# First queries, u and the u and z gates computed as 13 pairs by seven products ahead of attention

## The diff under test

The first two queries, all of u, zg (the gate of u) and z (the gate of attention) are taken out of the attention stage. They are computed as 13 pairs of chunks between the key and value stage and the first head. A pair takes seven products of 8 matmuls each, 56 in place of 64, with two sets of four PSUM banks in turn. ScalarE saves two products, VectorE forms the sums of the weights of the next pair and the sums of the products; three sums and two differences of x are formed once. The mixing of group g follows in the pair after its u, in two halves, both in the bank that also serves the pair's product 6; that product comes sixth in `PAIR_ORDER`. The three sums of x are stored to memory and loaded again for the gate stage. The other queries and ten of the memory chunks (qc 0 to 5, zc 0 to 3) now lie between the score tiles of the heads (`FILL`), and six memory chunks stay for the memory heads. The scores of the blocks come earlier in each head. In the last block the key groups precede the value groups, so that x can be loaded back sooner.

```diff
-TURN_1, TURN_0, BLOCKS = 8, 20, 28
+TURN_1, TURN_0 = 8, 20
+BLOCKS, TURN_SEL = 5, 13
+UZ = lambda g: (("zg", g), ("u", g))
+ZZ = lambda h: (("z", h), ("z", h + 1))
+PAIRS = [(("q", 0), ("q", 1)), UZ(0), ZZ(0), UZ(1), UZ(2), ZZ(2), UZ(3), UZ(4), ZZ(4), UZ(5), UZ(6), UZ(7), ZZ(6)]
+PAIR_ORDER = (1, 2, 0, 3, 4, 6, 5)
+LASTP = len(PAIRS) - 1
+PAIR_OF = {name: n for n, pair in enumerate(PAIRS) for name in pair}
+MIX_IN = {PAIR_OF["u", g] + 1: g for g in range(8)}
+FILL = [(("q", 2), ("qc", 0)), (("q", 3), ("qc", 1)), (("q", 4), ("qc", 2)), (("q", 5), ("qc", 3)),
+        (("q", 6), ("zc", 0)), (("q", 7), ("zc", 1)), (("qc", 4), ("zc", 2)), (("qc", 5), ("zc", 3))]
+LATE_CHUNKS = [("qc", 6), ("qc", 7), ("zc", 4), ("zc", 5), ("zc", 6), ("zc", 7)]
...
+        x12p = R_MG[:, 8 * KB + 32 * VW:8 * KB + 32 * VW + 4096].rearrange("p (k t) -> p k t", k=8)
+        x21p = R_MG[:, 4096:8192].rearrange("p (k t) -> p k t", k=8)
+        xs_in = [R_Y[:, 0:4096], R_Y[:, 4096:8192], P(68, 4096)]
+        xs_at = [t.rearrange("p (k t) -> p k t", k=8) for t in xs_in]
+        pw_0, pw_1, pw_odd, pw_even = R_Y[:, 8192:15360], R_Y[:, 17408:24576], P(0, 7168), P(40, 7168)
+        pw = [(pw_0 if n == 0 else pw_1 if n == 1 else (pw_even, pw_odd)[n % 2]).rearrange("p (m k n) -> p m k n", m=7, k=8) for n in range(len(PAIRS))]
...
-        for bl in range(1, 6):
+        for bl in range(1, 5):
             GROUPS += [(bl, "k", 0), (bl, "k", 1), (bl, "v", 0), (bl, "k", 2), (bl, "k", 3), (bl, "v", 1)]
+        GROUPS += [(5, "k", 0), (5, "k", 1), (5, "k", 2), (5, "k", 3), (5, "v", 0), (5, "v", 1)]
...
+            for n in range(len(PAIRS)):
+                if n < 4:
+                    e.wait_ge(pe_s, (29, 33, 35, 35)[n], 6)
+                    if n == 2:
+                        e.wait_ge(dve_s, 35, "22")
+                else:
+                    e.wait_ge(pe_p, n - 2, 5)
+                for f, (name, c) in enumerate(PAIRS[n]):
+                    s = l_pw(n, f)
+                    h.dma_start(out=pw[n][:, 2 * f:2 * f + 2, :, :].rearrange("p m k n -> p (m k) n"), in_=wA[rows_of[name] + c]).then_inc(s.handle, s.up("pair", n, by=16))
...
+            e.wait_ge(pe_p, 0, 5)
+            h.dma_start(out=R_Y[:, 8192:16384], in_=vn_s).then_inc(st_vn.handle, st_vn.up("back", by=16))
+            for i in range(3):
+                e.wait_ge(dve_xs, i)
+            h.dma_start(out=xs_s[:, 0:8192], in_=R_Y[:, 0:8192]).then_inc(st_xs.handle, st_xs.up("a", by=16))
+            h.dma_start(out=xs_s[:, 8192:12288], in_=xs_in[2]).then_inc(st_xs.handle, st_xs.up(by=16))
...
+            def pair_product(n, m):
+                b0 = 4 * (n % 2)
+                bank, w, moving = [(0, 4, xs_at[0]), (1, 0, xs_at[1]), (2, 3, xs_at[2]), (1, 1, x22), (2, 2, x11), (0, 6, x12p), (3, 5, x21p)][m]
+                if m == 0:
+                    e.wait_ge(dve_xs, 0)
+                    e.wait_ge(dve_pw, n, 0)
+                    banks.take(e, (b0,), ("p", n, "a"), (dve_p, n, "11"))
+                elif m == 1:
+                    e.wait_ge(dve_xs, 1)
+                    e.wait_ge(l_pw(n, 0), "pair", n)
+                    banks.take(e, (b0 + 1,), ("p", n, "b"), (dve_p, n, "b-w"))
+                elif m == 2:
+                    e.wait_ge(dve_xs, 2)
+                    e.wait_ge(l_pw(n, 1), "pair", n)
+                    banks.take(e, (b0 + 2,), ("p", n, "c"), (dve_p, n, "c+s"))
+                elif m == 3:
+                    e.wait_ge(act_p, n, "s2")
+                    e.wait_ge(dve_pw, n, 2)
+                elif m == 4:
+                    e.wait_ge(dve_p, n, "w")
+                    e.wait_ge(dve_pw, n, 3)
+                elif m == 5:
+                    e.wait_ge(act_p, n, "s1")
+                    e.wait_ge(dve_xp, 0)
+                    e.wait_ge(dve_pw, n, 1)
+                else:
+                    e.wait_ge(dve_xp, 1)
+                    e.wait_ge(dve_pw, n, 1)
+                    banks.take(e, (b0 + 3,), ("p", n, "d"), (dve_p, n, "22"))
+                for kc in range(8):
+                    if m in (3, 4):
+                        for j in ((2, 3) if m == 3 else (0, 1)):
+                            e.wait_ge(l_xr[j])
+                    i = h.matmul(PS[b0 + bank][:, :], lhsT=pw[n][:, w, kc, :], rhs=moving[:, kc, :], start=kc == 0 and m not in (3, 4, 5), stop=kc == 7, skip_group_check=m in (3, 4, 5))
+                i.then_inc(pe_p.handle, pe_p.up(n, m))
+            for n in range(len(PAIRS)):
+                last = (4 * (n % 2) + 3,)
+                if n in MIX_IN:
+                    e.wait_ge(st_vn, "back")
+                    mix(last, MIX_IN[n], 0)
+                if n == 3:
+                    transpose_sel(last, 0)
+                for m in PAIR_ORDER:
+                    pair_product(n, m)
+                    if m == 3 and n in MIX_IN:
+                        mix(last, MIX_IN[n], 1)
+                    if m == 3 and n == 1:
+                        block_scores(last, 0)
...
+                early, late = FILL[hd]
                 for ui in range(NU):
                     score(hd, ui)
                     spread((3,), *early, 0, SIDE_0, ui)
@@ -835,6 +903,8 @@
                     spread((3,), *late, 0, SIDE_2, ui)
                     if ui == BLOCKS and nxt < 8:
                         block_scores(SCORES, nxt)
+                    if ui == TURN_SEL and nxt < 8:
+                        transpose_sel(SCORES, nxt)
                     for done in PV_AT.get(ui, ()):
                         pv(hd, done)
                     if ui == TURN_1 and hd >= 1:
@@ -844,14 +914,6 @@
                 for n in range(LAG):
                     proj(SCORES, *late, 1, range(4 * n, 4 * n + 4))
                     pv(hd, NU - LAG + n)
-                if nxt < 8:
-                    transpose_sel(SCORES, nxt)
-                    proj(SCORES, "u", nxt, 0)
-                    mix(SCORES, nxt)
-                    proj(SCORES, "u", nxt, 1)
-                    proj(SCORES, "z", nxt, 0)
-                    proj(SCORES, "z", nxt, 1)
...
+            proj(SIDE, "qc", 6, 0)
+            turn_out(SIDE, 7, 1)
+            proj(SIDE, "qc", 6, 1)
+            side = [(name, c, half) for name, c in LATE_CHUNKS[1:] for half in range(2)]
             for hc in range(4):
-                c = 2 * hc + 2
-                side = [("qc", c), ("qc", c + 1), ("zc", c), ("zc", c + 1)] if hc < 3 else []
                 for half in range(2):
                     for mt in range(2):
                         score_c(hc, half, mt)
-                        if hc < 3:
-                            proj(SIDE, *side[half], mt)
+                        if hc < 3 and side:
+                            proj(SIDE, *side.pop(0))
...
+            for n in range(len(PAIRS)):
+                b0 = 4 * (n % 2)
+                e.wait_ge(pe_p, n, 1)
+                if n:
+                    e.wait_ge(dve_p, n - 1, "b-w")
+                else:
+                    e.wait_ge(dve_s, 35, "22")
+                h.copy(out=t_b, in_=PS[b0 + 1][:, :]).then_inc(act_p.handle, act_p.up(n, "s2"))
+                if n:
+                    pair_summed(n - 1)
+                e.wait_ge(pe_p, n, 0)
+                if n >= 2:
+                    e.wait_ge(act_p, n - 1, "22")
+                elif n:
+                    e.wait_ge(dve_p, 0, "22")
+                h.copy(out=t_a, in_=PS[b0][:, :]).then_inc(act_p.handle, act_p.up(n, "s1"))
+                e.wait_ge(pe_p, n, 3)
+                pair_tile(n, 0, 1, PS[b0 + 1][:, :], "21")
+                e.wait_ge(pe_p, n, 4)
+                pair_tile(n, 1, 0, PS[b0 + 2][:, :], "12")
+            pair_summed(LASTP)
...
+            def sum_own(k0, k1):
+                ks = slice(k0, k1)
+                if k0:
+                    e.wait_ge(pe_s, 31, 6)
+                    e.wait_ge(pe_proj, "mv", 7, 1)
+                for j in ((1, 3) if k0 else (0, 2)):
+                    e.wait_ge(l_xr[j])
+                for i, (a, b) in enumerate(((x11, x22), (x21, x22), (x11, x12))):
+                    h.tensor_tensor(out=xs_at[i][:, ks], in0=a[:, ks], in1=b[:, ks], op=ALU.add).then_inc(dve_xs.handle, dve_xs.up(i, k1) if k0 else dve_xs.up(i))
+            def sum_pw(n):
+                w = pw[n]
+                for f in range(2):
+                    e.wait_ge(l_pw(n, f), "pair", n)
+                h.tensor_tensor(out=w[:, 4], in0=w[:, 0], in1=w[:, 3], op=ALU.add).then_inc(dve_pw.handle, dve_pw.up(n, 0))
+                h.tensor_tensor(out=w[:, 5:7], in0=w[:, 0:2], in1=w[:, 2:4], op=ALU.add).then_inc(dve_pw.handle, dve_pw.up(n, 1))
+                e.wait_ge(dve_pw, n, 1)
+                h.tensor_tensor(out=w[:, 1], in0=w[:, 1], in1=w[:, 0], op=ALU.subtract).then_inc(dve_pw.handle, dve_pw.up(n, 2))
+                h.tensor_tensor(out=w[:, 2], in0=w[:, 2], in1=w[:, 3], op=ALU.subtract).then_inc(dve_pw.handle, dve_pw.up(n, 3))
...
+            def mixed(g, hb):
+                cs = slice(hb * 512, (hb + 1) * 512)
```

(206 more changed lines are left out.)

219 lines of the change are left out of this document (96 added, 123 removed).

## The program it belongs to

```python
proj = x @ w_in
q_a, k_a, v_a, z_a, u_g, v_g, z_g, q_c, z_c, g_logit = jnp.split(proj, split_at, axis=-1)
# A: 8 heads of 128, key blocks of 256: the own block (causal) and the 3 past blocks with the best q . mean(k)
y_a = _moba_attention(q_a, k_a, v_a) * jax.nn.silu(z_a)
# B: gelu(u) * (tril(w_s[g]) @ layer_norm(gelu(v)) + b_s), chunks of 128 positions, 8 groups g
y_g = _spatial_gating(u_g, v_g, w_s, b_s, ln_v_g, ln_v_b) * jax.nn.silu(z_g)
# C: 4 heads of 256 over 256 memory tokens
y_c = _memory_attention(q_c, mem_k, mem_v) * jax.nn.silu(z_c)
gates = jax.nn.sigmoid(g_logit).reshape(b, s, 3, d)
merged = gates[:, :, 0] * (y_a @ w_branch_attn) + gates[:, :, 1] * (y_g @ w_branch_sgu) + gates[:, :, 2] * (y_c @ w_branch_mem)
x = _layer_norm(DN_ALPHA * x + merged @ w_out, ln_g, ln_b)    # x: (2, 4096, 2048)
```

## The kernel as it stood

| what | value |
|---|---|
| time, median of 3 runs | 1600.74 us |
| span of the profiled execution, slowest core (2) | 1598.7 us |
| spans of the 8 cores | 1583.9 to 1598.7 us |
| TensorE matmul busy | 1559.9 us, 98% |
| VectorE busy | 930.7 us, 58% |
| ScalarE busy | 483.4 us, 30% |
| GpSimd busy | 118.1 us, 7% |
| share of TensorE in the chain that ended last | 92% |
| mean granted TensorE clock, core 2 | 0.990 |

### Its profile

One profiled execution on the slowest core, in us unless ns is written; L12 is line 12 of the kernel. 1 busy time (PEld: TensorE's weight loads), 2 busy tenths in 40 slices (PEclk: granted clock), 3 DMA queues, 4 the chain that ended last, 5 costly groups with the idle time before them and its releaser, 6 DMA issues.

```text
span 1598.7 us, 26201 instructions; the slowest of 8 cores (1583.9 to 1598.7 us)
## 1 busy us (share of the span) xinstructions
PE 1559.9 (98%) x9128; PEld 833.8 (52%) x9128; DVE 930.7 (58%) x1695; ACT 483.4 (30%) x870; POOL 118.1 (7%) x227
## 2 busy tenths in 40 slices
PE   7999989999999899999999999999999999999997
PEld 3444567666666466655555544444444444444443
DVE  2875674444554255555555445776565566665388
ACT  2210122222223267766666522221111111111000
POOL 3100000000000000000000010001111111110000
PEclk9999999999999999999999999999999999999999
DMA  9997947999886945566665264244454445557722
GB/s 135 178 171 196 197 89 116 150 157 130 147 144 184 216 127 130 151 167 157 164 166 115 41 106 66 42 90 80 85 87 80 80 79 81 88 90 231 261 106 106
DMA packets 81071, 207.28 MB, mean 130 GB/s; under 512 B 9904, under 2 KB 41392, under 8 KB 74416
## 3 DMA queue, kind: packets, MB, share of 16 engines
q0 software_dynamic: 32112, 110.18, 44.0%
q1 hardware_dynamic: 42304, 89.14, 17.8%
q10 hardware_dynamic: 6528, 6.29, 1.4%
HBM read 283.77 MB, written 40.37 MB: 203 GB/s over the span
## 4 chain that ended last, share of the span: by engine, by line
PE 92%; DMA 3%; DVE 2%; issue 1%; another core or an unknown queue 1%; ACT 0%; POOL 0%; SPq 0%; DVEq 0%; ACTq 0%; POOLq 0%
PE ps L667 20%; PE ps L911 18%; PE ps L950 10%; PE ps L744 8%; PE ps L747 8%; PE ps L959 6%; PE ps L807 4%; PE ps L785 4%; PE ps L643 3%; PE ps L651 3%; PE ps L633 2%; PE ps L705 2%; PE ps L625 1%; DMA R_Y<-xc 1%; DMA R_MG<-wBvg 1%
## 5 line engine op out<-in xcount | busy, mean ns | idle before, releaser
L667 PE MATMUL ps<-R_XT,R_P 128*128 128x512 bf16 x1440 | 366.3, 380 | 0.6 <-ACT R_P L1011 0.6
L667 PEld LDWEIGHTS ps<-R_XT,R_P 128*128 128x128 bf16 x1440 | 137.9, 98 | 129.1 <-issue 0.9
L1092 ACT ACTIVATE R_P<-ps 128x512 bf16<-128x512 f32 (+2 forms) x320 | 169.0, 557 | 34.4 <-PE ps L785 26.1
L911 PE MATMUL ps<-R_XT,R_P 128*128 128x512 bf16 x768 | 169.8, 379 | 0.3 <-issue 0.3
L950 PE MATMUL ps<-R_Y,R_P 128*128 128x512 bf16 x736 | 162.6, 379 | 0.0
L1469 DVE TENSOR_TENSOR R_P<-R_P 128x512 bf16<-128x512 bf16 (+2 forms) x336 | 114.0, 371 | 36.0 <-ACT R_P L1092 29.6
L911 PE MATMUL ps<-R_P 128*128 128x512 bf16 x576 | 128.6, 379 | 0.4 <-ACT R_MG L1011 0.4
L911 PEld LDWEIGHTS ps<-R_XT,R_P 128*128 128x128 bf16 x768 | 75.1, 98 | 91.1 <-issue 0.8
L807 PEld LDWEIGHTS ps<-R_MG,R_P 128*128 128x128 bf16 x1152 | 89.9, 99 | 61.9 <-issue 7.3
L807 PE MATMUL ps<-R_MG,R_P 128*128 128x129 bf16 x1152 | 115.7, 221 | 4.1 <-DMA R_MG<-v_scr 4.1
L950 PEld LDWEIGHTS ps<-R_Y,R_P 128*128 128x128 bf16 x736 | 72.0, 98 | 86.8
(11 more groups left out here) (196 smaller groups left out, 2084.4 us busy)
## 6 DMA issues: line engine op xcount, KB each, us to landing
R_P<-wA POOLq DMA_DIRECT2D x94, 512.0 KB, 7.0
R_P<-wbr POOLq DMA_DIRECT2D x46, 256.0 KB, 5.7
R_MG<-v_scr SPq DMA_DIRECT2D x8, 1056.0 KB, 13.3
wo_scr<-wo POOLq DMA_DIRECT2D x16, 512.0 KB, 10.7
R_MG<-kT_scr SPq DMA_DIRECT2D x8, 1024.0 KB, 12.9
v_scr<-R_P SPq DMA_DIRECT2D x12, 528.0 KB, 8.1
R_Y<-xc POOLq DMA_DIRECT2D x3, 2048.0 KB, 19.9
R_P<-xc POOLq DMA_DIRECT2D x3, 2048.0 KB, 22.2
```

The source lines that it names most:

```text
L667: i = h.matmul(PS[bank_of[name]][:, :], lhsT=ws[sl][:, kc, :], rhs=xT[:, kc, half * 512:(half + 1) * 512], start=kc == 0, stop=kc == 15)
L911: i = h.matmul(PS[bank][:, :], lhsT=gw[n % 2][:, w, kc, :], rhs=moving[:, kc, :], start=kc == 0 and m not in (3, 4, 5), stop=kc == 7, skip ...
L1092: h.activation(out=pT[k % NP][:, 0:w], in_=PS[banks.of("s", hd, ui)][:, 0:w], func=AF.Exp, scale=SCALE_A).then_inc(act_exp.handle, act_exp ...
```

## Timing with the edit

Run time went up by 3.5%.

| | before | after |
|---|---|---|
| time, median | 1600.53 us (4 runs) | 1657.63 us (4 runs) |
| ratio, 95% interval | 1 | 1.0353 [1.0331, 1.0375] |
| span of the profiled execution | 1598.7 us | 1654.3 us |
| PE busy | 1559.9 us | 1559.9 us |

Slower by some 56 us, outside the range.

The account below looks back on a forecast made before the run. The prediction took TensorE to set the pace between 440 and 980 us. A gain of 31 us, less 27 us of bank waits and 4 us of others, came to about nothing: 1602 us, range 1585 to 1617 us.

Parts of the forecast that it names:

- 104 matmuls fewer, worth 23 us, and 8 us from the wait for the first head's values and the half clock behind it: Pairs and first head: 832 matmuls become 728, saving 23 us; a 4.1 us wait and some 4 us after it go.
- A wait for the bank in nine pairs, 3 us each, 27 us: Eight mixing pairs and the first block scores' pair: TensorE waits 3 us each for VectorE to free the bank, 27 us.
- Nothing for the clock behind these waits: After the nine bank waits in the pairs: the forecast added no time for half clock beyond its 27 us of waiting.
- 4 us for the rest: Where the normed v comes back and where the memory heads run out of chunks: a few more waits, say 4 us.
- Slower, 1620 us, if the weights land late: Pairs: weights landing later than 7 us in lengthen nine waits by 2 us each, 1620 us; slower by over 0.2%: 0.37.

## Looking back

### Why the prediction was wrong

The prediction was 1602 us, no change, in a range of 1585 to 1617 us; measured were 1657.63 us against 1600.53.

**The main cause.** In eight of the 13 pairs the second half of a mixing sits in the bank of product 6, and VectorE adds its bias only after it has formed the weight sums of the next pair and two sums of products. (The last pair has no next one and waits 2.2 us; the longest wait is 8.2 us.) TensorE waits there 37.0 us in all, 3.1 us more for the block scores in the same manner, and runs at half clock behind it, that is at 1.2 in place of 2.4 GHz. With the bias moved ahead of these sums, and nothing else but the first block scores, the kernel took 1609.94 us: that order made 46.6 of the 56 us.

**The account** from the first query to the first branch product, in us: less work for TensorE at full clock, 505.4 to 485.0, 20.4 off; half clock, 485.0 to 507.0, 22.0 on; idle time, 6.2 to 63.4, 57.2 on. Together 58.8 on. The 485.0 us are what the same matmuls took at a granted clock of 1.00, in the run with the bias first and the memory chunks spread. The forecast's sum was nothing; its four misses below are 6.5, 13.1, 22.0 and 17.2 us.

- *104 matmuls fewer, worth 23 us, and 8 us from the wait for the first head's values and the half clock behind it.* Right in kind, a little too large: 20.4 us of work, in which that half clock is included, and the 4.1 us wait make 24.5, not 31. Where the other 6.5 us stayed was not looked into.
- *A wait for the bank in nine pairs, 3 us each, 27 us.* The mechanism was right, the place and the chain of operations too; the term was mis-sized at 40.1 us. With the weights of pairs 4 to 12 not loaded at all the eight waits for the bias are 27.3 us, 3.4 each; the landing of the weights, which the prediction had kept for its slow case, added the other 10 us. In one pair a load took 10.9 us and the wait 8.2.
- *Nothing for the clock behind these waits.* This is the step that failed. The prediction itself booked 4 us for a half clock that follows one wait of 4.1 us in the kernel before, and then set up nine waits of that kind without it. Matmuls put into the eight waits, useless ones, made the kernel 13.6 us faster: that much the half clock cost behind these waits, and in all three stages it is 22.0 us. The Trainium skill's page "TensorE: Matmul & The Clock Gate", section "HAM oscillation — how this bites in real kernels", describes a loop that falls back to the low clock at each wait for data and pays for it in every turn. The trace agrees, with a wait for a bank in place of data: 16 matmuls in 4.92 us after a wait and 3.62 us without one.
- *4 us for the rest.* Mis-sized at 21.2 us: idle time rose by 12.0 us in the memory heads and first gate products (1.5 to 13.5), the heads idle 8.2 us where it was 0.6 beside the wait for the first values, and 1.6 us came in the pairs. In the heads TensorE now waits 3.8 us for the selection of blocks and 2.7 us for masked scores; what brought these two on was not tried. In the memory stretch two waits come where no chunk is left to fill VectorE's division: 5.3 us for the division itself, and 6.8 us for the weight sums of the first gate pair, which stand behind the next division in VectorE's order. The granted clock was 0.50 from 1059 to 1074 us there.
- *Slower, 1620 us, if the weights land late.* The stated way was real, but a quarter of the wait (10 of 37 us); it did not lead to 56 us by itself.

**What is left of the gain.** With the bias first and the memory chunks spread, the kernel took 1603.18 us, 1.002 [1.0001, 1.0038] of the time before. Its stages hold 20.4 us less work and 25.1 us of idle time, 18.9 more than before: so the saved products are given back in small waits spread over the pairs (7.3 us), the heads (7.9) and the memory stretch (9.9). Whether those can be filled was not tried.

### What to carry to other kernels

When a side task borrows a bank of the main stream, ask which engine frees it and what stands ahead of that operation in its order: an operation that frees a bank goes before work for the next turn, above all before work that waits for a load. The Trainium skill's page "Perfetto Trace Analysis", section "Matmuls" under "Optimizing Tensor Performance", has independent groups of matmuls rotate through different banks, so that emptying one overlaps the next. Here the mixing and product 6 took one bank in turn within a pair, and the trace shows the price, 4.6 us a time; a bank of its own for the mixing was not tried. Price such a wait of TensorE with the half clock that follows it: nine here cost 40 us of waiting, and in eight of them the clock cost a good 13 us more. Not every wait has that price: one of 1.6 us in the pairs was followed by eight matmuls in 1.89 us, at full clock.

### What the runs showed of the hardware

A stream of matmuls that does nothing useful can pay: 128 of them saved 13.6 us, because TensorE came out of its waits at 2.4 and not at 1.2 GHz. Between the memory heads and the gates, the granted clock was 0.50 from 1059 to 1074 us: the burst of work between the idle stretches of 5.3 and 6.8 us (3.6 us long) did not bring it back, the work after the second did. And a reciprocal of 128x512 on VectorE took 3.36 us against 0.69 us for a multiplication of the same size. For each half of a memory head VectorE makes one such reciprocal and multiplications behind it, 5.8 us from the start to the last one that TensorE waits for; with one projection (3.6 us) beside it TensorE waited 1.8 us for them in the run with the chunks spread. With no projection left it waited 5.3 us:

```profile
1053.05 3.36 DVE L1688 RECIPROCAL rden<-ps 128x512 f32<-128x512 f32 x1 [2.45 <-PE ps L938]
...
1058.17 0.69 DVE L1693 TENSOR_TENSOR otmp<-ps,rden 128x512 f32<-128x512 f32 x1
...
1059.01 1.01 PE L937 MATMUL ps<-R_P 128*128 128x512 bf16 x2 [5.27 <-DVE otmp L1693]
```
